# Expert weights of an eight-pair MoE loop loaded as whole 4 MB matrices instead of 2 MB halves

**Trace summary.** One profiled execution on the slowest core, in us unless ns is written; L12 is line 12 of the kernel. 1 busy time (PEld: TensorE's weight loads), 2 busy tenths in 40 slices (PEclk: granted clock), 3 DMA queues, 4 the chain that ended last, 5 costly groups with the idle time before them and its releaser, 6 DMA issues.

```text
span 1241.1 us, 13752 instructions
## 1 busy us (share of the span) xinstructions
PE 1164.1 (94%) x5533; PEld 515.1 (42%) x5533; DVE 279.8 (23%) x673; ACT 187.7 (15%) x441; POOL 56.4 (5%) x68
## 2 busy tenths in 40 slices
PE   4999999999988899899999999999999998989898
PEld 1445464443423233334344454753434434343333
DVE  1146533121010101021232354312021110202013
ACT  1224322010000000001021343210001100000010
POOL 0412000000000000000013020000000000000000
PEclk9999999999999999999999999999999999999999
DMA  9999999999999999999997559899999999999997
GB/s 375 383 383 375 414 423 429 424 431 427 429 427 427 429 429 428 429 427 429 420 392 259 203 196 397 339 391 413 426 428 428 428 428 428 428 430 428 427 425 296
DMA packets 60084, 494.18 MB, mean 398 GB/s; under 512 B 5490, under 2 KB 6658, under 8 KB 28420
## 3 DMA queue, kind: packets, MB, share of 16 engines
q1 hardware_dynamic: 56992, 485.88, 94.5%
q0 software_dynamic: 2864, 7.46, 1.9%
q10 hardware_dynamic: 180, 0.17, 0.0%
HBM read 490.72 MB, written 3.16 MB: 398 GB/s over the span
## 4 chain that ended last, share of the span: by engine, by line
PE 72%; DMA 24%; issue 2%; ACT 1%; SPq 1%; DVE 1%; POOL 0%; DVEq 0%
PE bank L1190 39%; PE bank L942 12%; DMA ring<-in_w_up 9%; DMA ring<-in_w_gate 7%; DMA ring<-in_w_down 6%; PE bank L952 3%; PE bank L1140 3%; PE bank L898 3%; PE bank L1151 3%; DMA ring<-in_w_in_ab 2%; PE bank L874 2%; PE bank L1216 1%; PE bank L959 1%; PE bank L997 1%; PE bank L1246 1%
## 5 line engine op out<-in xcount | busy, mean ns | idle before, releaser
L1190 PE MATMUL bank<-ring,hT 128*64 128x512 f32 x2520 | 574.3, 606 | 48.0 <-issue 20.1
L1190 PEld LDWEIGHTS bank<-ring,hT 128*64 128x64 f32 x2520 | 191.2, 139 | 401.6 <-issue 392.8
L942 PE MATMUL bank<-ring,hT 128*128 128x512 f32 x320 | 141.8, 600 | 3.1 <-DMA ring<-in_w_in_ab 2.4
L942 PEld LDWEIGHTS bank<-ring,hT 128*128 128x128 f32 x320 | 60.5, 192 | 79.9 <-issue 77.3
L1983 DVE TENSOR_TENSOR work<-work,bank 128x512 f32<-128x512 f32 x56 | 38.5, 688 | 164.0 <-PE bank L1151 163.8
L1976 DVE TENSOR_TENSOR work<-work,bank 128x512 f32<-128x512 f32 x32 | 22.0, 688 | 223.6 <-PE bank L1190 198.8
L1190 PE MATMUL bank<-work,hT 128*64 128x512 f32 x284 | 69.5, 593 | 0.0
L1140 PE MATMUL bank<-work 128*128 128x128 f32 x512 | 60.3, 275 | 0.0
L1140 PEld LDWEIGHTS bank<-work 128*128 128x128 f32 x512 | 58.7, 192 | 1.6 <-issue 1.6
L1519 ACT ACTIVATE hT<-bank 128x512 f32<-128x512 f32 x32 | 19.0, 595 | 256.9 <-PE bank L1246 256.9
L2024 DVE COPY work<-bank 128x512 f32<-128x512 f32 x14 | 9.7, 692 | 207.3 <-PE bank L1190 207.3
(11 more groups left out here) (220 smaller groups left out, 754.4 us busy)
## 6 DMA issues: line engine op xcount, KB each, us to landing
ring<-in_w_gate SPq DMA_DIRECT2D x56, 2048.0 KB, 17.7
ring<-in_w_up SPq DMA_DIRECT2D x50, 2048.0 KB, 17.2
ring<-in_w_down SPq DMA_DIRECT2D x46, 2048.0 KB, 17.0
ring<-in_w_mod SPq DMA_DIRECT2D x23, 2048.0 KB, 11.1
work<-in_w_up SPq DMA_DIRECT2D x8, 2048.0 KB, 15.2
ring<-in_w_down SPq DMA_DIRECT2D x14, 1024.0 KB, 14.7
ring<-in_w_in_c SPq DMA_DIRECT2D x6, 2048.0 KB, 21.1
ring<-in_w_in_ab SPq DMA_DIRECT2D x4, 2048.0 KB, 21.6
```

The costliest lines, as they stand in the source:

```text
L942: ins = pe.matmul(b[:, 0:n], hT[:, c, t * P:(t + 1) * P], w[:, c, 0:n], start=i == 0, stop=i == DC - 1)
L1190: ins = pe.matmul(bank[banks[j]][64 * e:64 * e + 64, :], lhs[:, 4 * h + c, 64 * e:64 * e + 64], weights(e, c, j), start=(h, c) == (0, 0), ...
```

**Old kernel.**

- time, median of 3 runs: 1243.92 us (1243.08 to 1244.58)
- the profiled execution: its own time / its span: 1242.9 us / 1241.1 us
- HBM read: 490.72 MB, 398 GB/s over the span
- PE busy: 1164.1 us (94%)
- DMA queue of the weights (q1): 485.88 MB, 94.5% of the 16 engines
- chain that ended last: PE 72%, DMA 24%, issue 2%

**Reference program.**

```python
hid = silu(einsum('nd,edf->enf', n, w_gate)) * einsum('nd,edf->enf', n, w_up)
hid = hid * gates.T[:, :, None]          # gates: zero but for a token's two experts
y   = einsum('enf,efd->nd', hid, w_down) # w_gate, w_up, w_down: (2 layers, 16 experts, 1024, 1024)
```

**Change tried.**

- The six slots become three homes of 4 MB (32 KB per partition), and `work[:, 3072:11264]` is a fourth. They form two sides of two homes, one home per expert of the pair.
- From pair 3 on a whole matrix is one transfer. The six matrix pairs of two expert pairs alternate between the sides, and the loop body holds two expert pairs (`matrix_pair` twice); pairs 3 to 6 and the gate of pair 7 are loaded so, the rest of pair 7 in one half and in the pieces of before.
- A transfer waits until the matrix that last lay in its home is fully multiplied. TensorE waits for both whole matrices at the first of their two products.
- TensorE's order in a pair: the scatter comes ahead of the gate product (before: behind its first half), the gather ahead of both transposes of the hidden rows (before: between them).
- The order in which the slots come free for the attention's weights of layer 1 changes with `FREED_LAST` and `FREED_BY`.

```diff
...
+RING_HOME = (5, 3, 4, 2, 0, 1)
+FREED_LAST = (5, 1, 0, 3, 2, 4)
+FREED_BY = {5: 5, 0: 7, 1: 8, 3: 9, 2: 10, 4: 11}
...
-        ring = [sb(f"ring{i}", [P, DC, UC]) for i in range(SLOTS)]
-        flat = [r[:, :, :].rearrange("p c n -> p (c n)") for r in ring]
+        whole_ring = [sb(f"ring{i}", [P, 2 * DC * UC]) for i in range(SLOTS // 2)]
+        flat = [whole_ring[i // 2][:, DC * UC * (i % 2):DC * UC * (i % 2 + 1)] for i in RING_HOME]
+        ring = [r.rearrange("p (c n) -> p c n", c=DC) for r in flat]
...
-            first = list(range(SLOTS)) if l == 0 else [MOE_RING[0][(i - OUTSIDE) % SLOTS] for i in range(SLOTS)]
+            first = list(range(SLOTS)) if l == 0 else [MOE_RING[0][i] for i in FREED_LAST]
...
+        def matrix_slots(l):
+            first, second, third = (whole_ring[RING_HOME[a] // 2][:, :] for a, _ in pairs_of[l])
+            return ((first, second), (work[:, 3072:3072 + 2 * DC * UC], third))
+        def matrix_loaded(l):
+            first, second, third = (moe_ld[l][r] for r in (MOE_RING[l][1], MOE_RING[l][3], MOE_RING[l][5]))
+            return ((first, second), (ahead_ld[l][0], third))
+        def matrix_turn(i, n, m):
+            q = 3 * n + m
+            return q % 2, 80 + 48 * i + 16 * (q // 2)
...
-                def load_in_turn(k, at, wait):
-                    slot = moe_slot(l, k - OUTSIDE)
-                    sp.wait_ge(moe_used[l], wait)
-                    sp.sem_inc(turns, 1)
-                    load(k, at, flat[slot], moe_ld[l][slot])
+                def load_matrices(at, i, odd, frees):
+                    for m, w in enumerate((a["w_gate"], a["w_up"], a["w_down"])[0:len(frees)]):
+                        side, _ = matrix_turn(i, odd, m)
+                        flat_w = w[l].rearrange("e k n -> (e k n)")
+                        for e in range(2):
+                            sp.wait_ge(*frees[m][e])
+                            sp.sem_inc(turns, 1)
+                            src = flat_w[bass.ds(at[e], D * D)].rearrange("(p r) -> p r", p=P)
+                            sp.dma_start(matrix_slots(l)[side][e], src).then_inc(matrix_loaded(l)[side][e], 16)
+                def used_in_turn(n, k):
+                    return n * MOE_UNITS + (SLOTS + k + 1)
+                def frees_of(n):
+                    return [[(moe_used[l], used_in_turn(n, 4 * m - 6 + e)) for e in range(2)] for m in range(3)]
...
-                def units_of(n, i):
-                    at = [sp.snap(i * (2 * D * D) + e * D * D) for e in range(2)]
-                    for k in range(MOE_UNITS):
-                        load_in_turn(k, at[k % 2], n * MOE_UNITS + (k + 1))
-                def last_units(n):
+                def last_units(n, i):
                     at = [(2 * (PAIRS - 1) + e) * D * D for e in range(2)]
-                    for k in range(LAST_PIECES[0][0]):
-                        load_in_turn(k, at[k % 2], n * MOE_UNITS + (k + 1))
+                    load_matrices(at, i, 0, frees_of(n)[0:1])
+                    for e in range(2):
+                        src = a["w_up"][l].rearrange("e k n -> (e k n)")[at[e]:at[e] + D * D].rearrange("(p h r) -> h p r", h=2, p=P)[0]
+                        sp.wait_ge(moe_used[l], used_in_turn(n, e - 4))
+                        sp.dma_start(matrix_slots(l)[1][e][:, 0:4 * D], src).then_inc(matrix_loaded(l)[1][e], 16)
                     for i, (k, c0, c1) in enumerate(LAST_PIECES):
                         w, order = (a["w_up"], "(p h r) -> h p r") if k < 8 else (a["w_down"], "(h p r) -> h p r")
                         for e in range(2):
-                            slot = moe_slot(l, k + e - OUTSIDE)
-                            src = w[l].rearrange("e k n -> (e k n)")[at[e]:at[e] + D * D].rearrange(order, h=2, p=P)[k // 2 % 2]
+                            h = k // 2 % 2
+                            src = w[l].rearrange("e k n -> (e k n)")[at[e]:at[e] + D * D].rearrange(order, h=2, p=P)[h]
                             if c0 == 0:
-                                sp.wait_ge(moe_used[l], n * MOE_UNITS + (k + e + 1))
-                            cols = slice(D * c0, D * c1)
-                            sp.dma_start(flat[slot][:, cols], src[:, cols]).then_inc(last_ld[l][i], 16)
+                                sp.wait_ge(moe_used[l], used_in_turn(n, k + e - 8))
+                            to = matrix_slots(l)[1 if k < 8 else 0][e][:, D * (4 * h + c0):D * (4 * h + c1)]
+                            sp.dma_start(to, src[:, D * c0:D * c1]).then_inc(last_ld[l][i], 16)
...
-                with sp.Fori(3, PAIRS - 1) as i:
-                    units_of(i, i)
+                def starts(i):
+                    return [i * (2 * D * D) + e * D * D for e in range(2)]
+                def two_pairs(i, first, second):
+                    load_matrices(first, i, 0, frees_of(2 * i + 3))
+                    load_matrices(second, i, 1, frees_of(2 * i + 4))
+                load_matrices(starts(3), 0, 0, [[(moe_used[l], used(2, 5)), (moe_used[l], used(2, 7))],
+                                                [(m["up_done"], 4), (moe_used[l], used(2, 11))], frees_of(3)[2]])
+                load_matrices(starts(4), 0, 1, frees_of(4))
+                two_pairs(1, starts(5), starts(6))
                 sp.wait_ge(rounds_ready, l + 1)
                 more = sp.value_load(rounds[0:1, 0:1], min_val=0, max_val=ROUNDS_MAX - 1)
                 with sp.If(more > 0):
                     with sp.Fori(0, more) as r:
-                        units_of(r * PAIRS + (PAIRS - 1), PAIRS - 1)
-                        with sp.Fori(0, PAIRS - 1) as i:
-                            units_of(r * PAIRS + i + PAIRS, i)
+                        two_pairs(r * (PAIRS // 2) + 2, starts(PAIRS - 1), starts(0))
+                        with sp.Fori(0, PAIRS // 2 - 1) as i:
+                            two_pairs(r * (PAIRS // 2) + i + 3, [sp.snap(at) for at in starts(i * 2 + 1)], [sp.snap(at) for at in starts(i * 2 + 2)])
                 sp.nop()
-                last_units(more * PAIRS + (PAIRS - 1))
+                last_units(more * PAIRS + (PAIRS - 1), more * (PAIRS // 2) + 2)
...
-                    sp.wait_ge(moe_used[0], more * (PAIRS * MOE_UNITS) + (PAIRS * MOE_UNITS + g - N0 + 1))
+                    sp.wait_ge(moe_used[0], more * (PAIRS * MOE_UNITS) + ((PAIRS - 1) * MOE_UNITS + SLOTS + 1 + FREED_BY[FREED_LAST[g - N0]]))
...
+                def matrix_product(turn_of, n, k, banks, lhs, ready, half_done=None):
+                    mat, h = k // 4, k // 2 % 2
+                    side, count = matrix_turn(*turn_of, mat)
+                    slots = matrix_slots(l)[side]
+                    if h == 0:
+                        for e in range(2):
+                            pe.wait_ge(matrix_loaded(l)[side][e], count)
+                    pe.wait_ge(ready, 2 * n + 1 + h)
+                    for j in range(2):
+                        if (k, j) == (0, 1):
+                            pe.wait_ge(ready, 2 * n + 2)
+                        for c in range(4):
+                            for e in range(2):
+                                at = D * (4 * h + c) + UC * j
+                                ins = pe.matmul(bank[banks[j]][64 * e:64 * e + 64, :], lhs[:, 4 * h + c, 64 * e:64 * e + 64],
+                                                slots[e][:, at:at + UC],
+                                                start=(h, c) == (0, 0), stop=(h, c) == (1, 3), tile_position=(0, 64 * e))
+                                if (j, c) == (1, 3):
+                                    ins.then_inc(moe_used[l], 1)
+                        if half_done and j == 0:
+                            ins.then_inc(half_done, 1)
...
-                def hidden_transposed(n, h):
-                    pe.wait_ge(m["hid_done"], 2 * n + h + 1)
+                def hidden_transposed(n, h, whole=False):
+                    pe.wait_ge(m["hid_done"], 2 * n + (2 if whole else h + 1))
                     for c in range(4):
-                        ins = pe.transpose(bank[4 + h][:, c * P:(c + 1) * P], quarter(hid, h, c), K("ident"))
+                        ins = pe.transpose(bank[4 + h][:, c * P:(c + 1) * P], channels(hid, 4 * h + c) if whole else quarter(hid, h, c), K("ident"))
...
+                def matrix_pair(n, i, odd):
+                    scatter(n)
+                    gates_transposed(n)
+                    matrix_product((i, odd), n, 0, (0, 1), hgT, m["hg_ready"])
+                    matrix_product((i, odd), n, 2, (0, 1), hgT, m["hg_ready"], m["gate_half"])
+                    pe.wait_ge(m["gt_ready"], n + 1)
+                    matrix_product((i, odd), n, 4, (2, 3), hgT, m["hg_ready"])
+                    matrix_product((i, odd), n, 6, (2, 3), hgT, m["hg_ready"], m["up_half"])
+                    pe.wait_ge(m["y_added"], 4 * n + 4)
+                    gather(n + 1)
+                    hidden_transposed(n, 0, whole=True)
+                    hidden_transposed(n, 1, whole=True)
```

(61 more changed lines are left out.)

**Estimate beforehand.** The prediction took the DMA engines to bound the expert loops. From 1243.9 us it subtracted 1.5 us for fewer, larger transfers and counted no loss elsewhere, giving 1242.4 us, range 1237.5 to 1251.

**After the run.** New time over old: 1.0107, so slower.

The changed kernel takes 1257.34 us (median of 4, 1254.8 to 1258.49) against 1244.25 us (4 runs): ratio 1.0107, 95% interval 1.0095 to 1.0119. It is slower by 13.1 us, outside the predicted range of 1237.5 to 1251, and on the side to which the prediction gave 0.26. The profiled execution (1258.49 us, span 1256.7) is the slowest of the four; it is 15.6 us behind the span of before.

A forecast was written before the change was run, and what follows sets the result against it.

The forecast's parts named there:

- the side to which the prediction gave 0.26: Whole kernel: slower than before by over 0.2%, chance 0.26.
- the DMA engines bound the loops: Expert loops of both layers: DMA share full at 428 to 429 GB/s, a pair's 25.2 MB taking 58.8 us.
- whatever leaves them without a gap leaves the time alone: Expert loops: a change that leaves the DMA engines without a gap does not alter the time.
- the gain of the 4 MB transfers: About 226 MB of the 491 MB: half as many transfers save at most 3.4 us, counted as 1.5 us.
- the clock loss: Longer single wait before w_up: a product after idle time takes 8.78 instead of about 7.0 us, once or twice per pair.
- 2 to 4 us of lead remain: Loop: homes come free 5.6 us before the next transfer is due; after slower products 2 to 4 us are left.
- the queue needs little lead: DMA queue in the loop: little lead suffices, as a 2 MB unit took 19.7 us to land with four in flight.
- the start of the loop frees its homes no later than before: Start of the expert loop: homes come free no later than in the kernel before; no loss counted.
- the last pair keeps its pieces, so its tail stays: End of the loop: the last pair is still loaded in pieces, so its tail is unchanged; no loss counted.
- The strongest way to the other side: Late w_up and w_down homes: queue dry about 1 us once or twice in each of ten pairs, about 1256 us.

**Why the prediction was wrong.**

The main cause of the 13.1 us is that TensorE waits for both experts' whole matrices before the first product on them. With 2 MB transfers and that wait kept, in the homes of the change, the kernel was at 1.0132 of the kernel before; with the wait for one half per product it was at 1.0009. The wait is worth about 15 us, of which the larger transfers give back 2 to 3.

- The prediction said that the DMA engines bound the loops, and that whatever leaves them without a gap leaves the time alone. This was right for the loops. Where the DMA engines had no gap they ran at 428 GB/s before and 431 GB/s after. It was taken to hold for the ends as well, and there it is wrong.
- It put the gain of the 4 MB transfers at 1.5 us, at most 3.4. The sign was right. At 431 instead of 428 GB/s, 226 MB take 3.7 us less. The changed kernel stood 0.0025 below its copy with 2 MB transfers, about 3 us, though the intervals of the two ratios overlap a little.
- It said that after the clock loss 2 to 4 us of lead remain, and that the queue needs little lead. The first half came out, the second half is the step that failed. TensorE's idle time ahead of w_up grew to 5.3 to 5.5 us in pairs 4 to 6 of layer 0, and the w_up products behind it took 15.4 to 16.7 us instead of 13.95, a loss of 1.5 to 2.8 us where 1.7 had been read from an idle time of 2.2 us. So the next transfer was issued 2.4, 3.3 and 3.8 us before the last one in the queue landed, and in these three turns the DMA engines had a gap; in the turns of layer 0's loop with a lead of 5.1 us or more they had none. In the worst of them, at 512.65 us, only 7 of the 16 DMA engines still had a packet when the transfer was issued, though the queue's last transfer landed only at 515.0, and the rate was 287 GB/s between 512 and 516 us. I had no row for how long before its end a queue must get more work, and assumed that it was short. In all, the gaps cost a net 3.3 us in layer 0's loop and 3.1 us in layer 1's.
- It said that the start of the loop frees its homes no later than before. This failed as well. The first gate product of layer 0's loop waited for whole matrices, 8.63 us, and ended at 373.35 us; w_down was issued behind it, 3.1 us before the queue's end (before: from 364.06 us on), and the DMA engines fell to 311 GB/s between 372 and 376 us. Layer 1's loop starts with such a gap too, 213 GB/s between 982 and 986 us.
- The clock is what turns the wait ahead of w_up into gaps: with 3.6 us of useless matmuls in TensorE's idle time the changed kernel took 1248.06 us (ratio 1.0046), with the w_up products at 13.96 us and the DMA engines full from 376 us on in layer 0's loop. The Trainium skill, TensorE: Matmul & The Clock Gate, HAM oscillation, describes the same: a matmul loop whose waits for data let the clock fall starts each group of matmuls cold. This trace agrees for the w_up products of pairs 4 to 6 (clock 0.54 from 495 to 502 us, behind 5.50 us of idle time).
- It said that the last pair keeps its pieces, so its tail stays: this step failed as well. The pieces were kept, but TensorE reached them late. From the landing of pair 6's whole w_up on it had 85.5 us of work (556.49 to 642.01 us), while the four matrix pairs left, 33.6 MB, take the DMA engines 78 us. It ended 6.2 us after the last piece had landed (635.8 us), where before it had ended 2.1 us after it (632.4 and 630.3 us): then it could multiply the first half of a matrix while the second was landing. In the profiled execution the end cost 4.5 us in layer 0 and 2.9 us in layer 1, and 2.5 us were still there when the clock no longer fell (layer 1's first product at 641.97 us with the idle time filled, 639.45 before). Halving single matrices near the end didn't help (1.0039 and 1.0052): then another whole matrix held TensorE.
- The strongest way to the other side was named, with 1256 us: the clock loss pushes the release past its due time. The time came out there, but only about half of it that way; the ends of the loops weren't in it, so that the price fits is in part luck. It was given too little weight, and the range was cut off below it although its price was stated.
- The homes were not the cause: the addresses of the slots cost nothing (0.9993 when they alone were changed), and homes, order of work and release of whole homes together at most 0.2% (1.0009 with halves and their waits).

Open: whether the loss at the ends can be avoided while the loop keeps its whole matrices; no run shows a way.

**What to carry to other kernels.**

A loop that the DMA bounds has two margins to check when transfers grow: how long before the queue runs dry the buffers come free, and how much work the compute engine still has when the last large piece lands, against the bytes still to come. Here leads of 2.4 to 3.8 us were too short and leads of 5.1 us were enough. Count both with the wait for the larger piece, and with TensorE at the lower clock behind the longer idle time. If TensorE must idle longer, a few matmuls into a free bank can be worth more than they cost: here they brought the ratio from 1.0107 to 1.0046.

**What the runs showed of the hardware.**

- Behind 5.1 to 8.6 us of idle time a group of 64 matmul records took 15.4 to 16.7 us instead of 13.95; behind 1.7 to 1.8 us it took 13.95. In between, the length of the idle time alone does not decide: in the changed kernel it took 13.97 us behind 3.47 us and 15.65 us behind 3.71 us, and in the kernel before 32 records took 8.78 us in one place and 7.09 us in another, both behind 2.55 us.
- A 4 MB transfer with 32 KB per partition runs at 431 GB/s, a 2 MB one with 16 KB at 428, both in stretches in which the DMA engines had no gap. The Trainium skill, DMA: Bandwidth & Descriptors, Anatomy of one DMA, puts the fixed cost of a transfer (issued from GpSimd there, from SyncE here) at some 2 us. No run here measures that cost by itself; with a full queue, half as many transfers changed the rate by 0.7%.
- The 16 DMA engines do not run out of work at the same moment. In the changed kernel's trace 16 of them have a packet at 512.2 us, 7 at 512.6 and 4 at 513.4, while the last transfer of the queue lands at 515.0; the next one had been issued at 512.65 us, and the rate between 512 and 516 us was 287 GB/s.
